# Reordering small transfers, casts and waits around the state loop of a hybrid decoder step

**Profile.** How to read it: one execution, slowest core, us unless ns; L and a number is a source line. 1 busy time by engine, 2 the same in 40 slices (tenths; PEclk the granted TensorE clock), 3 DMA queues, 4 the chain that set the end, 5 groups by cost and what they waited for, 6 DMA issues and landing times.

```text
span 2004.0 us, 38581 instructions
## 1 busy us (share of the span) xinstructions
PE 1933.3 (96%) x15881; PEld 1786.5 (89%) x15881; DVE 1049.1 (52%) x1264; ACT 763.0 (38%) x997; POOL 112.9 (6%) x85
## 2 busy tenths in 40 slices
PE   8999989898978999999999999999999999999997
PEld 7999756688955766799999999999999999999997
DVE  6755837787863520355545555555444455444343
ACT  5333203643423110344444444444444444333332
POOL 0000010433410000000000000000000000000000
PEclk9999989998988999999999999999999999999999
DMA  6454374344647999744455554444444444544443
GB/s 261 166 185 152 123 230 137 84 146 137 226 156 265 327 385 385 270 168 167 167 190 190 187 177 167 167 167 167 164 163 162 164 166 153 206 167 165 159 169 122
DMA packets 105435, 376.40 MB, mean 188 GB/s; under 512 B 28898, under 2 KB 38754, under 8 KB 78210
## 3 DMA queue, kind: packets, MB, share of 16 engines
q1 hardware_dynamic: 78514, 344.13, 48.5%
q0 software_dynamic: 4576, 18.92, 2.8%
q10 hardware_dynamic: 22256, 12.13, 2.2%
HBM read 357.53 MB, written 17.58 MB: 187 GB/s over the span
## 4 chain that ended last, share of the span: by engine, by line
PE 91%; ACT 2%; DMA 2%; SPq 2%; DVE 1%; issue 1%; ACTq 0%; DVEq 0%
PE ps L1128 14%; PE ps L1129 14%; PE ps L1130 14%; PE ps L493 10%; PE ps L1083 5%; PE ps L1085 5%; PE ps L1084 5%; PE ps L828 4%; PE ps L526 3%; PE ps L525 3%; PE ps L527 3%; PE ps L1039 1%; DMA arena<-in_kT 1%; PE ps L988 1%; PE ps L537 1%
## 5 line engine op out<-in xcount | busy, mean ns | idle before, releaser
L2128 DVE TENSOR_TENSOR weights_lo<-ring,weights_hi 128x2048 fp32r<-128x2048 f32 (+1 forms) x152 | 305.9, 2012 | 284.7 <-ACT weights_hi L1627 284.7
L1129 PE MATMUL ps<-h_lo,weights_hi 128*128 128x288 f32 x1408 | 416.1, 296 | 0.0
L1128 PE MATMUL ps<-h_hi,weights_hi 128*128 128x288 f32 x1408 | 414.6, 294 | 0.4 <-DVE weights_lo L2128 0.4
L1130 PE MATMUL ps<-h_hi,weights_lo 128*128 128x288 f32 x1408 | 412.5, 293 | 0.0
L1627 ACT ACTIVATE weights_hi<-ring 128x2048 fp32r<-128x2048 f32 (+1 forms) x152 | 257.1, 1691 | 367.4 <-PE ps L1130 358.3
L1130 PEld LDWEIGHTS ps<-h_hi,weights_lo 128*128 128x128 f32 x1408 | 265.1, 188 | 0.0
L1128 PEld LDWEIGHTS ps<-h_hi,weights_hi 128*128 128x128 f32 x1408 | 264.2, 188 | 0.6 <-DVE weights_lo L2128 0.6
L1129 PEld LDWEIGHTS ps<-h_lo,weights_hi 128*128 128x128 f32 x1408 | 264.4, 188 | 0.1
L493 PE MATMUL ps<-hT,ring 128*128 128x288 f32 x928 | 246.0, 416 | 8.0 <-DMA ring<-in_wst 6.6
L493 PEld LDWEIGHTS ps<-hT,ring 128*128 128x128 f32 x928 | 172.6, 192 | 62.6 <-issue 11.8
L1128 PE MATMUL ps<-act_hi,weights_hi 128*128 128x288 f32 x704 | 208.4, 296 | 0.0
(11 more groups left out here) (407 smaller groups left out, 3273.7 us busy)
## 6 DMA issues: line engine op xcount, KB each, us to landing
ring<-in_wst SPq DMA_DIRECT2D x207, 1024.0 KB, 4.9
ring<-in_wdn SPq DMA_DIRECT2D x64, 704.0 KB, 4.0
arena<-in_v SPq DMA_DIRECT2D x64, 512.0 KB, 5.9
arena<-in_kT SPq DMA_DIRECT2D x112, 256.0 KB, 5.4
arena<-chunk_ar_bk ACTq DMA_DIRECT2D x24, 256.0 KB, 3.8
arena<-in_ki SPq DMA_DIRECT2D x64, 64.0 KB, 2.6
arena<-in_kT SPq DMA_DIRECT2D x8, 512.0 KB, 6.4
arena<-in_xT SPq DMA_DIRECT2D x4, 592.0 KB, 6.7
```

The lines of the kernel that those rows point to most:

```text
L1128: mm(out, W_HI[:, (u - U_FF) % 2, w], hi, start=start, stop=False)
L1129: mm(out, W_HI[:, (u - U_FF) % 2, w], lo, start=False, stop=False)
L1130: return mm(out, W_LO[:, u % 4, w], hi, start=False, stop=stop)
L2128: tt(W_LO[:, u % 4, 0:m], raw, W_HI[:, at, 0:m].bitcast(F32), ALU.subtract).then_inc(sem("w_split"), 1)
```

**Starting point.**

| | before |
|---|---|
| profiled execution, us | 2005.82 |
| its span, us | 2004.0 |
| PE busy | 1933.3 us, 96% |
| DVE busy | 1049.1 us, 52% |
| ACT busy | 763.0 us, 38% |
| POOL busy | 112.9 us, 6% |
| chain that ended last | PE 91%, ACT 2%, DMA 2%, SPq 2%, DVE 1% |

**Computes.**

```python
proj = h @ p['w_in']                       # one big input projection
qa, ka, va, qi, ki, wi, ga, gb = _split_last(proj[..., :N_IN_A], COLS_A)
o_a = attn_fn(qa, ka, va, qi, ki, wi)      # top-k attention; samples read paged keys and values
o_b, wkv = _rwkv7(pb, pb_prev, wkv0, p)    # recurrence with a state per head:
def step(S, inp):
    r_t, dec_t, k_t, v_t, a_t, b_t = inp
    sa = jnp.einsum('bhij,bhj->bhi', S, a_t)
    S = S * dec_t[:, :, None, :] + sa[..., None] * b_t[:, :, None, :] + v_t[..., None] * k_t[:, :, None, :]
    return S, jnp.einsum('bhij,bhj->bhi', S, r_t)
mixed = jax.nn.sigmoid(ga) * (o_a @ p['w_pa']) + jax.nn.sigmoid(gb) * (o_b @ p['w_pb'])
x = x + mixed @ p['w_o']
x = x + (jax.nn.silu(h2 @ p['w_gate']) * (h2 @ p['w_up'])) @ p['w_down']
```

**Modification.** On SyncE's queue the loads of the weight units 35 and 36 (`U_VKQ + 4`, `+ 5`) and 37 stand earlier among the index pages and the gram stores. On ScalarE the first chunk's inverse and value rows stand ahead of the first high parts; in each chunk the high parts of weights that may be made by then stand ahead of the wait for the turned rows and between the value rows and the key rows. TensorE's first state product waits for the four evictions of value rows, and the wait for all eight stands one group of products later. On VectorE the last rotation stands ahead of the restoration of `hT`, and the loads of the first sample's last three key pages wait for less of it.

```diff
--- before.py
+++ after.py
@@ -384,15 +384,16 @@
             ki_pages(0, 8)
             units(22, U_VKQ + 4, unit)
             sp.wait_ge(sem("dve_stage"), 4)
+            units(U_VKQ + 4, U_VKQ + 5, unit)
             ki_pages(1, 0, 8)
             for c in range(NCH):
                 sp.wait_ge(sem("gram_out"), c + 1)
                 sp.dma_start(gram_d[c], GS[:, c % 2, :]).then_inc(sem(f"gram_stored{c % 2}"), 16)
                 ki_pages(1, 8 + c, 9 + c)
+            units(U_VKQ + 5, U_VKQ + 6, unit)
             ki_pages(2, 0, 8)
-            units(U_VKQ + 4, U_VKQ + 5, unit)
+            units(U_VKQ + 6, U_VKQ + 7, unit)
             ki_pages(2, 8)
-            units(U_VKQ + 5, U_VKQ + 7, unit)
             sp.wait_ge(sem("sidx"), 1)
             ki_pages(3)
             def first_keys(p0, p1):
@@ -429,8 +430,10 @@
                         sem(f"v_in{b % 2}"), 16)
 
             sp.wait_ge(sem("chunk_done"), NCH + 1)
-            sp.wait_ge(sem("first_h_split"), 5 * 4 + 8)
-            first_keys(5, NPG)
+            sp.wait_ge(sem("unit_read"), U_GA)
+            first_keys(5, 6)
+            sp.wait_ge(sem("first_h_split"), 5 * 4 + 6)
+            first_keys(6, NPG)
             sp.wait_ge(sem("k_in0"), 16 * NPG)
             pages = keys_of(1)
             k_half(pages, 0, 0, 4)
@@ -849,7 +852,7 @@
 
                 pe.wait_ge(sem("sgr_in"), 16 * (n + 1))
                 pe.wait_ge(sem("sar_in"), 16 * (n + 1))
-                pe.wait_ge(sem("turned_out"), 8 * n + 8)
+                pe.wait_ge(sem("turned_out"), 8 * n + 4)
                 pe.wait_ge(sem("state"), n + 1)
 
                 def x_out(h):
@@ -869,6 +872,7 @@
 
                 pe.wait_ge(sem("sti_in"), 32 * (n + 1))
                 pe.wait_ge(sem("x_out"), 2 * n + 2)
+                pe.wait_ge(sem("turned_out"), 8 * n + 8)
                 for h in range(HB):
                     row, j = 64 * (h % 2), h // 2
                     ins = mm(ps[4][row:row + CH, j * 64:(j + 1) * 64], STI[row:row + CH, j, :], XS[row:row + CH, j, :],
@@ -1460,15 +1464,15 @@
                 while 48 * (evicted[0] - 8) <= to and evicted[0] < 3 * HA:
                     evict(KT * (evicted[0] + 1))
 
+            act.wait_ge(sem("inv_stored"), 32 * NCH)
+            stage_inverse(0)
+            values(0)
             act.wait_ge(sem("pidx_sum"), 2 * IH)
             act.wait_ge(sem("wkv_out"), 16)
             key_weights_high()
             key_weights_high()
             for a, b, high in V_HI:
                 fn(high[:, :, :], hT[:, a:b, 0:NT], ACT.Copy).then_inc(sem("first_h_high"), 1)
-            act.wait_ge(sem("inv_stored"), 32 * NCH)
-            stage_inverse(0)
-            values(0)
             def turned(dst, n0, rows):
 
                 for q in range(4):
@@ -1483,8 +1487,10 @@
                 if n == 1:
                     act.wait_ge(sem("bank_free"), U_VKQ + 2 + HA)
                     act.dma_start(o_v, VA).then_inc(sem("v_out"), 16)
+                progress(loop_part(n, 0)[1])
                 act.wait_ge(sem("turned"), n + 1)
                 turned(UV, 2, CH)
+                progress(loop_part(n, 1)[0] + 12)
                 turned(BR, 4, 0)
                 if n < NCH - 1:
                     stage_b(n + 1)
@@ -1962,14 +1968,15 @@
                     sem("first_h_split"), 1)
             for n in range(NCH):
                 chunk(n)
+            rotate(HA - 1)
             dve.wait_ge(sem("unit_read"), U_GA)
             for a, b, high in V_HI:
                 tt(hT[:, a:b, 0:NT], H_LO[:, a:b, 0:NT].bitcast(F32), high[:, :, :].bitcast(F32), ALU.add).then_inc(
                     sem("first_h_split"), 1)
-            rotate(HA - 1)
             for name, n in (("sbk_in", 32), ("sti_in", 32), ("sar_in", 16), ("sgr_in", 16)):
                 dve.wait_ge(sem(name), n * NCH)
             dve.wait_ge(sem("sv_done"), 2 * NCH)
+            dve.wait_ge(sem("first_h_split"), 5 * 4 + 8)
             nc.vector.memset(QZ[:, 0:HA * NSAMP], 0.0).then_inc(sem("qz_zero"), 1)
             ch(tt(SEL[0:NSAMP], c_("dmask")[0:NSAMP].unsqueeze(1).broadcast_to([NSAMP, NB, NSAMP]),
                bc(c_("oneseq")[0:NSAMP, 0:NB], [NSAMP, NB, NSAMP]), ALU.mult))
```

**Outcome.** New time over old: 0.989, so faster.

The changed kernel takes 1981.44 us, the median of 5 executions (1976.86 to 1983.66), against 2004.12 us before (1995.92 to 2007.09): 22.7 us less, a ratio of 0.989 with a 95% interval of 0.9864 to 0.9916. The profiled executions have spans of 2004.0 and 1979.1 us, 24.9 us apart.

The account below looks back on a forecast made before the run. The prediction took TensorE to bound the kernel, through its idle time and clock. Its terms summed as 6.6 + 2 + 15 + 2 = 25.6 us, and 2004.1 - 25.6 = 1978.5 us, with a range of 1968 to 1991 us.

Parts of the forecast that it names:

- The late weight unit: Weight unit issued on SyncE behind the index pages: sending it ahead of the gram stores saves TensorE's whole 6.6 us wait.
- The first chunk: Chunk 0's value rows come first; of TensorE's 5.4 us wait only the turns move into idle time: 2 us.
- The loop of chunks: High weight parts made before the turns: waits of 8.9 us in three chunks go and the clock recovers, 15 us.
- the strongest rival: In the chunk loop, TensorE's wait for four evictions instead of eight is the main cause: 11 to 15 us; no chance given.
- The sample keys: TensorE waits 11.8 us for sample keys in three places; pages leaving with less to move win 2 us.
- The other side: Early high part delays evictions in eight chunks, clock stays low, key pages late: about 2015 us; slower by over 0.5%: 0.03.

**Why the prediction was nearly right in size, and where it was wrong.**

The forecast was 1978.5 us, a gain of 25.6; measured were 1981.44 us, a gain of 22.7 by the medians and of 24.9 between the two profiled executions. It had four terms. The total came out close in part by luck: one term was too small, one had the wrong sign, and within the largest two errors of 4 to 6 us cancelled.

- **The late weight unit, forecast 6.6 us, the wait itself.** The mechanism was right and the term too small: the stretch became 9.1 us shorter, and with the new load order alone the kernel took 1994.09 us against 2002.98, 8.9 us less (6.4 to 13.0). Across all traces the start took 345.2, 348.4 and 353.3 us in the three with the old load order and 336.1 to 343.4 us in the five with the new one. The step that failed was to count only the wait. TensorE ran at a granted clock of 0.66 over the 15 us around it, the lower of its two levels for much of that time, and in an execution of another kernel with the same load order at 0.63 to 0.72 up to 325 us, 32 us behind the wait. The page "TensorE: Matmul & The Clock Gate" of the Trainium skill describes, under "HAM oscillation — how this bites in real kernels", that products behind a wait for a DMA start at the low clock. The trace of the kernel before agrees: from 293 us, where the wait ended, to 297 us the granted clock was 0.50, which is the level of 1.2 GHz.
- **The first chunk, forecast a gain of 2 us, came out 0.9 us longer.** The forecast counted the turns that move into the idle time as won, expected waits behind them, and put nothing for the clock behind these; this step failed. The wait of 5.4 us for the value rows went, but waits of 3.1 us for the rounded activations and 1.5 us for their low parts came behind the turns, and chunk 0 then ran at a clock of 0.86 instead of 1.00: 4.6 us of waits instead of 5.4, but 22.7 us for the round of chunk 0 instead of the 19.7 that it takes with the old order. With ScalarE's old order of the first value rows put back in the changed kernel the stretch took 63.3 us instead of 66.2, so this part of the change costs 2.9 us in the trace; by time the two could not be told apart (1979.33 and 1981.44 us). Something else won most of it back: with TensorE's weaker wait as the only change the stretch took 63.4 us instead of 65.3.
- **The loop of chunks, forecast 15 us, came out at 15.3: the main cause of the measured gain.** In the kernel before, ScalarE rounded the next weights to their high part, which the three-part products of the input projection read, only behind the eight evictions of turned rows and the value rows of the next chunk; TensorE waited 8.9 us for it in three chunks and ran at 0.87 after it, and six rounds took 145.5 us. In the changed kernel, with the high parts made ahead of the wait for the turned rows, they took 130.2 us. Taking just the two lines that do it out of the changed kernel brought back the wait (9.1 us) and cost 14.3 us, 1995.78 against 1981.44 us. Over all traces the six rounds took 142.5 to 145.5 us in the four kernels with a late high part and 125.8 to 132.1 us in the four with an early one. TensorE's weaker wait (four evictions instead of eight ahead of the first state product), the strongest rival, could not be told from nothing alone: 2002.46 against 2002.98 us, and 145.5 us for the six rounds.
- **What that term left out, in both directions.** The forecast took 21.5 us for a round without the wait; it became 20.8, 0.7 us less, most likely since the weaker wait removed the waits at the state products once the high parts were in time (21.4 us with the high parts alone). And one round, that of chunk 4, took 26.3 us. There VectorE was late: busy for 93 to 96% of the three rounds ahead, it took 6.7 us for two updates of the sample states beside GpSimd's subtractions instead of 4.65 in the kernel before. Its copy ended 2.5 us after TensorE had stopped for it, and the clock fell to 0.87. With 4.4 us of top-k work moved from chunk 3 to chunks 4 and 5 the round took 20.8 us, the six rounds 125.8 instead of 130.2, and the kernel 1976.32 us, 5.1 us less than as changed by medians whose intervals overlap. The two errors cancelled: six rounds 0.7 us shorter than thought, one 5.5 us longer.
- **The sample keys, forecast 2 us, came out at 1.4.** The mechanism came as forecast: the last key page was issued 22.8 us behind the first state product of chunk 7 instead of 21.8, and landed within 5.0 us instead of 8.7. The first products on cached keys start 27.87 us behind that product instead of 30.54, so 2.67 us earlier; then TensorE waits 8.7 us for the second sample's keys instead of 6.9, and about half of it is lost again. New waits of 4.6 us for the mask and 2.8 us for the prompt's value rows stand where the wait of 5.7 us for the last rotation stood. This part was not run alone; its stretch took 88.6 to 90.0 us in the four kernels without it and 85.7 to 88.0 us in the four with it.
- **The other side.** The forecast named as its strongest risk that the early high part would hold up the evictions and keep the clock low, for 2015 us. Rounds of 20.8 us at full clock show that it did not: the part is made while TensorE still works on products ahead of the turns, and is done 2.4 us before the evictions begin.

On this meeting of VectorE and GpSimd, the page "SBUF — State Buffer" of the Trainium skill says, under "SBUF: two separate sides", that a VectorE operation with two SBUF inputs and a GpSimd operation that reads SBUF exclude each other for a whole instruction. The trace of the changed kernel fits it: the first update started at 457.45 us beside a subtraction that ended at 459.79, the second at 460.91 beside one that ended at 463.11, and each ended 1.1 us behind its subtraction, about the 1.2 us that it takes alone. The exclusion itself is not to be seen in a trace.

Two things stay open. With the high parts ahead as the only change the kernel took 1994.45 us, 8.5 us less than before (5.4 to 11.8), while its loop had become 13.4 us shorter; part of the gap is the low clock behind the ring's wait, which in its profiled execution took 8 us more than in that of before, but one trace can't say so of ten executions. And why the clock stayed low for so different times behind the same wait was not found. By time alone, then, the new load order (8.9 us) and the early high part (8.5 us) are worth the same when each is the only change; that the loop is the main cause rests on the traces and on the 14.3 us that the early high part is worth in the changed kernel.

**What to carry to other kernels.**

Price a wait of TensorE with the clock behind it, by comparing a round that has the wait with one of the same work that has not; here the removal of 8.9 us of waits shortened six rounds by 13.4 us, and that of a wait of 6.6 us gave 8.9 by the medians. An engine that serves several consumers in program order should do what is needed next before it waits for what comes later, and in the rounds here a weaker wait helped only once that was so. After such a speed-up look for the engine that now fills its round: VectorE, 52% busy over the span and 93 to 96% in three rounds, made the next one 5.5 us longer, and moving 4.4 us of its work to later rounds took 4.3 us off the loop.

**What the runs showed of the hardware.**

- Behind the same wait of 6.4 to 6.6 us the granted clock was 1.00 from 300 us on in an execution of the kernel before and 0.63 and 0.72 until 325 us in one of a kernel with the same load order; the start of the program took 345.2 and 353.3 us in them. The kernel before spread over 12.4 us in 23 executions (1995.49 to 2007.9); whether for this reason is not shown.
- Two float32 operations of VectorE on 128x1024 took 1.22 us each alone and 3.43 and 3.29 us beside GpSimd's subtractions of the same size, which took 2.60 and 3.33 us instead of about 2.37.
- A longer wait did not mean a lower clock behind it: 5.4 us in one piece ahead of the turns left chunk 0 at 1.00 in five kernels; 3.1 us and then 1.5 to 3.4 us behind the turns left it at 0.82 to 0.86 in three.
- The 2.6 us that the list of waits puts down to `issue` were a wait for VectorE's copy, which ended 0.1 us before TensorE went on.
- Waits of only 2.0 and 2.6 us for that copy came with a granted clock of 0.93 and 0.87 over their round.
